# Neighbourhood attention: query and value projections laid between its sixteen items, with one pair of score banks

**Trace summary.** How to read it: one execution, slowest core, us unless ns; L and a number is a source line. 1 busy time by engine, 2 the same in 40 slices (tenths; PEclk the granted TensorE clock), 3 DMA queues, 4 the chain that set the end, 5 groups by cost and what they waited for, 6 DMA issues and landing times.

```text
span 2217.9 us, 37734 instructions
## 1 busy us (share of the span) xinstructions
PE 2179.4 (98%) x15156; PEld 1951.7 (88%) x15156; DVE 1780.8 (80%) x3512; ACT 1161.6 (52%) x2042; POOL 0.2 (0%) x4
## 2 busy tenths in 40 slices
PE   7999999999999999999999999999999999999998
PEld 7878889898889988996988897898888889979998
DVE  7888978689887898878898877577877876478898
ACT  4776556565553655558655645443222236376543
POOL 0000000000000000000000000000000000000000
PEclk9999999999999999999999999999999999999999
DMA  7426665466565566660666531015454523434663
GB/s 248 143 77 228 232 200 196 164 208 237 193 209 187 204 233 202 220 210 33 209 237 201 188 117 65 20 58 172 161 182 167 170 80 105 137 93 155 214 233 121
DMA packets 70014, 371.99 MB, mean 168 GB/s; under 512 B 7376, under 2 KB 16720, under 8 KB 38096
## 3 DMA queue, kind: packets, MB, share of 16 engines
q1 hardware_dynamic: 61328, 359.95, 47.9%
q10 hardware_dynamic: 8512, 9.63, 1.4%
HBM read 367.46 MB, written 1.05 MB: 166 GB/s over the span
## 4 chain that ended last, share of the span: by engine, by line
PE 88%; DVE 7%; ACT 3%; DMA 2%; issue 1%; ACTq 0%; DVEq 0%
PE ps L499 85%; DVE w_lo L2064 1%; DVE hid_f L2452 1%; DMA w_raw<-weights 1%; DVE hid_f L2474 1%; PE ps L780 1%; PE ps L843 1%; ACT hid_f L1587 1%; ACT hid_f L1597 1%; PE ps L827 0%; ACT w_hi L1387 0%; DVE X L2195 0%; PE ps L768 0%; DVE X L2342 0%; DVE a_both L2064 0%
## 5 line engine op out<-in xcount | busy, mean ns | idle before, releaser
L499 PE MATMUL ps<-a_both,w_hi 128*128 128x256 f32 (+1 forms) x4848 | 1052.8, 328 | 14.9 <-DVE a_both L2126 10.8
L499 PEld LDWEIGHTS ps<-a_both,w_hi 128*128 128x128 f32 x4848 | 805.6, 190 | 87.9 <-issue 13.0
L2064 DVE TENSOR_TENSOR w_lo<-w_raw,w_hi 128x1024 fp32r<-128x1024 f32 (+2 forms) x630 | 704.9, 1146 | 100.0 <-ACT w_hi L1387 82.2
L499 PE MATMUL ps<-a_both,w_lo 128*128 128x256 f32 (+1 forms) x3128 | 711.8, 292 | 0.0
L1387 ACT CAST w_hi<-w_raw 128x1024 fp32r<-128x1024 f32 (+2 forms) x434 | 400.0, 970 | 325.8 <-DMA w_raw<-weights 324.5
L499 PEld LDWEIGHTS ps<-a_both,w_lo 128*128 128x128 f32 x3128 | 520.1, 191 | 23.7
L499 PE MATMUL ps<-hid_both,w_hi 128*128 128x512 f32 (+2 forms) x2184 | 519.6, 348 | 1.1 <-DVE w_lo L2064 0.5
L499 PEld LDWEIGHTS ps<-hid_both,w_hi 128*128 128x128 f32 x2184 | 377.0, 190 | 53.3 <-issue 5.7
L499 PE MATMUL ps<-hid_both,w_lo 128*128 128x256 f32 (+2 forms) x1444 | 334.8, 304 | 0.0
L499 PEld LDWEIGHTS ps<-hid_both,w_lo 128*128 128x128 f32 x1444 | 234.1, 191 | 16.3
L1393 ACT CAST w_hi<-w_raw 128x1024 fp32r<-128x1024 f32 (+1 forms) x196 | 200.5, 1023 | 1.6 <-DMA w_raw<-weights 1.6
(11 more groups left out here) (239 smaller groups left out, 1899.8 us busy)
## 6 DMA issues: line engine op xcount, KB each, us to landing
w_raw<-weights SPq DMA_DIRECT2D x248, 1024.0 KB, 4.9
pe_sb<-weights SPq DMA_DIRECT2D x96, 512.0 KB, 5.7
w_raw<-weights SPq DMA_DIRECT2D x64, 704.0 KB, 4.0
pe_sb<-na_bias ACTq DMA_DIRECT2D x32, 128.0 KB, 2.2
X<-x_t SPq DMA_DIRECT2D x2, 512.0 KB, 7.2
X<-c_rows ACTq DMA_DIRECT2D x2, 512.0 KB, 4.1
qk<-qk ACTq DMA_DIRECT2D x4, 256.0 KB, 7.0
qk<-ctx_t ACTq DMA_DIRECT2D x1, 1024.0 KB, 5.7
```

The source lines that it names most:

```text
L499: return nc.tensor.matmul(out, stationary, moving, start=start, stop=stop)
L2064: return v.tensor_tensor(out, a, b.bitcast(F32), ALU.subtract)
```

**Timings so far.**

| what | value |
|---|---|
| time, median of 3 runs | 2218.97 us (2218.06 to 2219.67) |
| the profiled execution's own time | 2219.71 us |
| its span in the profile | 2217.9 us |
| TensorE busy | 2179.4 us, 98% of the span |
| TensorE weight loads busy | 1951.7 us, 88% |
| VectorE busy | 1780.8 us, 80% |
| ScalarE busy | 1161.6 us, 52% |
| mean granted TensorE clock | 0.997 of full speed |
| DMA | 371.99 MB, mean 168 GB/s |

**Task.**

```python
q, k, v = proj(h)          # qkv = t @ w_qkv + b_qkv, 1024 -> 3 x 16 x 64
qc, kc, vc = proj(hc)      # the context's queries are not needed here
...
s_lat = jnp.einsum('bqhd,bkhd->bhqk', q_row, k_strip).astype(jnp.float32) * scale + bias
s_lat = jnp.where(mask, s_lat, -jnp.inf)
s_ctx = jnp.einsum('bqhd,bkhd->bhqk', q_row, kc).astype(jnp.float32) * scale
p = jax.nn.softmax(jnp.concatenate([s_ctx, s_lat], -1), axis=-1).astype(v.dtype)
return jnp.einsum('bhqk,bkhd->bqhd', p, jnp.concatenate([vc, v_strip], 1))
...
out = o.transpose(1, 0, 2, 3, 4).reshape(b, s, NA_HEADS * NA_HEAD_DIM) @ w_o
```

**Change tried.** TensorE now runs one unit of queries ahead of the attention and the first of 22 pieces (a piece is one product of eight steps, a step three matmuls). The other pieces, in the order values, queries, values, and so on, are laid into the loop over the items, twelve steps behind the work of each of the first fourteen items. All pieces use one ring of two PSUM banks, and the scores one pair. The output of the attention goes where the queries were, since the operand of the projections is still read. ScalarE and VectorE split weights and take products at set places of the same loop: `na_split_unit` says which half unit is split behind which item. The stream of weights is reordered to match.

```diff
+        NA_S = (6, 7)
...
+        NA_STEP, NA_PIECES = 12, 22
+        def na_done(i):
+            return min(NA_PIECES, (KD + NA_STEP * (i + 1)) // KD)
+
+        def na_split_unit(i):
+            return {0: (1, (0, 1)), 1: (2, (0,)), 2: (2, (1,))}.get(i, (3 + (i - 4) // 2, (i % 2,)) if 4 <= i < 16 else (0, ()))
...
 (TensorE)
-                for _ in range(4):
-                    fm_unit("AA", parts(a_hi, a_lo, LAT))
...
-                pair_attention("na0", a, beside)
+                fm_unit("AA", xs)
...
+                def projections():
+                    for t in range(4):
+                        yield from value_tiles()
+                        if t < 3:
+                            yield from query_tiles()
...
+                project(KD)
+                for r in "DE":
+                    pe.wait_ge(taken[r], cnt.n[r])
+                for i in range(N + 3):
+                    if i < N:
+                        for e in "qk":
+                            pe.wait_ge(na_split[e], items[i]["tile"] + 1)
+                        wait(pe, m["s_taken"], i)
+                        pair_scores("na0", i, NA_S)
+                    if 2 <= i < N + 2:
+                        pe.wait_ge(m["p_ready"], i - 1)
+                        wait(pe, m["t_taken"], i - 2)
+                        pair_turn("na0", i - 2, PAIR_T)
+                    if i >= 3:
+                        pair_values("na0", i - 3, PAIR_O)
+                    if i < N - 2:
+                        project(NA_STEP)
+                    if i >= N - 2:
+                        out({N - 2: (0, 1), N - 1: (2, 3), N: (4, 5), N + 1: (6,), N + 2: (7,)}[i])
+                out_units(src, None, lambda: shift_mean(S), begun=1)
 (ScalarE)
+                for i in range(N + 3):
+                    if 2 <= i < N + 2:
+                        pair_copy("na0", i - 2, PAIR_T)
+                    if i < N:
+                        pair_exps("na0", i)
+                        if i + 2 < N:
+                            load_bias(i + 2)
+                    if i >= 3 and ITEMS["na0"][i - 3]["last"]:
+                        pair_high("na0", i - 3, PAIR_O)
+                    ahead_by, parts_ = na_split_unit(i)
+                    for j in parts_:
+                        split_half(first + 1 + ahead_by, j)
+                    for piece in range(na_done(i - 1), na_done(i)):
+                        if piece in queries:
+                            query(*queries[piece])
 (VectorE)
+                for i in range(N + 3):
+                    evict(range(evicted, na_done(i - 1)))
+                    evicted = max(evicted, na_done(i - 1))
+                    if i < N:
+                        pair_reduce("na0", i, NA_S, True)
+                    if 1 <= i <= N:
+                        pair_normalize("na0", i - 1)
+                    b = i - 4 if i < N else i - 3
+                    if b >= 0 and ITEMS["na0"][b]["last"]:
+                        pair_low("na0", ITEMS["na0"][b]["tile"], PAIR_O)
+                    while evicted in value_at and KD * (evicted + 1) < KD + NA_STEP * (i + 1):
+                        evict((evicted,))
+                        evicted += 1
+                    ahead_by, parts_ = na_split_unit(i)
+                    for j in parts_:
+                        split_half(first + 1 + ahead_by, j)
```

More of the change, by code:

```diff
@@ L6 @@
 import numpy as np
+import itertools
 ACT = mybir.ActivationFunctionType
@@ L389, in program, with output @@
         PAIR_SLOTS, MOBA_TURNED = 3, 7
+        NA_STEP, NA_PIECES = 12, 22
[3 more added lines that the diff above has]
+            return {0: (1, (0, 1)), 1: (2, (0,)), 2: (2, (1,))}.get(i, (3 + (i - 4) // 2, (i % 2,)) if 4 <= i < 16 else (0, ()))
+        def output(name, t, lo):
+            if name == "na0":
+                return (na_q_lo if lo else na_q_hi)[:, t, :]
+            return (a_lo if lo else a_hi)[:, t, LAT]
         def p_pair(name, i):
@@ L1362, in run_na, with value_tiles @@
-                a = parts(a_hi, a_lo, LAT)
-                for e in "qk":
-                    pe.wait_ge(na_split[e], KD)
-                pair_attention("na0", a, beside)
-                out_units(a, None, lambda: shift_mean(S), begun=1)
+                xs, src = parts(a_hi, a_lo), parts(na_q_hi, na_q_lo, slice(0, S))
+                fm_unit("AA", xs)
+                m, items = att["na0"], ITEMS["na0"]
+                N = len(items)
+                def value_tiles():
+                    u, made = start_unit("AAAA")
+                    for tt, (bank, p, (ready, _)) in enumerate(made):
+                        start_product("A", p)
+                        out = ps[:, bank, 0:KV]
+                        for k, (xh, xl) in enumerate(raw_tokens(tt)):
+                            c = slice(k * KV, (k + 1) * KV)
+                            weights_at(c)
+                            mm(out, xh, w_hi[:, u % SLOTS, c], k == 0, False)
+                            mm(out, xl, w_hi[:, u % SLOTS, c], False, False)
+                            last = mm(out, xh, w_lo[:, u % SLOTS, c], False, k == KD - 1)
+                            if k == KD - 1:
+                                last.then_inc(ready, 1)
+                            yield
@@ new lines, in query_tiles @@
+                def query_tiles():
+                    u, made = start_unit("AA")
+                    for j, (bank, p, (ready, _)) in enumerate(made):
+                        start_product("A", p)
+                        for k, x in enumerate(xs):
+                            last = fm_tile(ps[:, bank, 0:S], u % SLOTS, j * KD + k, x, k == 0, k == KD - 1)
+                            if k == KD - 1:
+                                last.then_inc(ready, 1)
+                            yield
+                def projections():
[3 more added lines that the diff above has]
+                            yield from query_tiles()
@@ new lines, in run_na, with project, out @@
+                work = projections()
+                def project(steps):
+                    for _ in itertools.islice(work, steps):
+                        pass
+                made_out = {}
+                def out(tiles):
+                    if not made_out:
+                        made_out["unit"], made_out["made"] = start_unit("AA")
+                        for _, p, _ in made_out["made"]:
+                            start_product("A", p)
+                    for k in tiles:
+                        pe.wait_ge(m["o_ready"], k + 1)
+                        for j, (bank, _, (ready, _)) in enumerate(made_out["made"]):
+                            last = fm_tile(ps[:, bank, 0:S], made_out["unit"] % SLOTS, j * KD + k, src[k], k == 0, k == KD - 1)
+                            if k == KD - 1:
+                                last.then_inc(ready, 1)
@@ L1602, in pair_high @@
                 t = ITEMS[name][b]["tile"]
-                nc.scalar.copy(a_hi[:, t, LAT], ps[:, banks[t % 2], 0:S]).then_inc(att[name]["o_hi"], 1)
+                nc.scalar.copy(output(name, t, False), ps[:, banks[t % 2], 0:S]).then_inc(att[name]["o_hi"], 1)
             def pair_attention(name, beside=None, behind=None, load_bias=None):
@@ L2013, in run_na, with query @@
                         ahead(u)
[L2014 to L2023, removed]
+                def query(k, made):
+                    bank, p, (s_, count) = made
+                    wait(act, s_, count)
+                    act.wait_ge(taken["A"], p)
+                    scaled_q = dict(scale=HD ** -0.5, bias=col("na_bq", k))
+                    nc.scalar.activation(na_q_hi[:, k, :], ps[:, bank, 0:S], ACT.Identity, **scaled_q).then_inc(na_high["q"], 1)
+                    nc.scalar.activation(q_sb[:, k, LAT], ps[:, bank, 0:S], ACT.Identity, **scaled_q).then_inc(taken["A"], 1)
                 def load_bias(i):
@@ L2028, in load_bias @@
                         act.dma_start(bias_ring[:, slot, S:2 * S], na_bias[i // 2 * 2 + e, i % 2]).then_inc(bias_loaded[slot], 16)
+                first, made = next_unit("AA")
                 for i in range(2):
                     load_bias(i)
[L2032 to L2039, removed]
+                for k in range(2):
+                    query(k, made[k])
+                queries = {}
+                for t in range(4):
+                    next_unit("AAAA")
+                    if t < 3:
+                        _, made = next_unit("AA")
+                        for j in range(2):
+                            queries[6 * t + 4 + j] = (2 * t + 2 + j, made[j])
+                N = len(ITEMS["na0"])
+                for i in range(N + 3):
[13 more added lines that the diff above has]
+                            query(*queries[piece])
                 layer_units(LAT, S, 1, True, "A")
@@ L2479, in pair_low @@
                 dve.wait_ge(att[name]["o_hi"], t + 1)
-                minus(a_lo[:, t, LAT], ps[:, banks[t % 2], 0:S], a_hi[:, t, LAT]).then_inc(att[name]["o_ready"], 1)
```

(41 more changed lines are left out.)

**Outcome.** About level: a run takes 0.18% more time than it did.

| | before | after |
|---|---|---|
| time, median of 12 runs each | 2217.86 us (2215.34 to 2221.36) | 2220.39 us (2219.09 to 2226.49) |
| ratio to before, 95% interval | | 1.0018 (1.0010 to 1.0026) |
| na stage in the trace | 136.43 us | 139.90 us |
| span of the profiled execution | 2217.9 us | 2217.3 us |

What follows compares the result with a forecast made beforehand. The prediction took TensorE to bound the kernel before and after; its terms, -4.3 + 2.8 + 2.5 + 2, gave about 3 us slower at most, taken as 1.5 us: 2220.5 us, range 2214 to 2226.

Steps and rivals of the forecast that it cites:

- waits of the transposes on the division removed: Attention: of 4.8 us for which the transposes wait for the division, some 4.3 us were expected to go.
- fourteen more crossings: TensorE going from projection to attention: 0.2 us a crossing, about 19 after and 5 before, so 2.8 us given back.
- late halves of two value units: Third and fourth value unit, later half split behind the item first needing it: 1 to 1.5 us waiting each, 2.5 in all.
- the end of the attention: Last item's output has almost no projection work left to hide it: an estimated 2 us given back.
- The first step that failed: Transposes in the attention: nearly all of their 4.8 us of waits for the division would go, some 4.3 us.
- The second step that failed: Sum of all terms: about 3 us slower at most, taken as 1.5 us as some waits overlap slack.

**Why the prediction was right in its time and wrong in two steps.**

The main cause of the loss is two kinds of waiting that the change brings to TensorE: the late half of two value units is split behind the very item that needs it, 1.9 us, and at the end of the attention VectorE splits weights of the output projection ahead of the last divisions while the last item's output has no work left to hide it, 1.8 us. With both put right in the changed kernel, by earlier splits and another order of the last output tiles, the stage went from 139.90 to 136.14 us, against 136.43 before, and the time to 0.9991 of before (0.9979 to 1.0002); the interleaving itself is worth 0.3 us.

The prediction was 2220.5 us, between 2214 and 2226, and the time is 2220.39. Its terms against what was measured, in us (a crossing is a change of TensorE from the projection to the attention):

| term | predicted | measured | from |
|---|---|---|---|
| waits of the transposes on the division removed | -4.3 | -3.0 | scores to values in thirteen items: 21.1 us before, 18.1 after |
| fourteen more crossings | +2.8 | about +2.5 | 14 x 0.18 in the changed kernel's trace |
| late halves of two value units | +2.5 | +1.9 | splits one item earlier |
| the end of the attention | +2 | +1.8 | splits out of the end 1.1, the rest with another order of the output tiles |
| sum | +3, taken as +1.5 | +3.2 | the stage in the trace grew by 3.47, so 0.3 stays open; 4.0 (2.2 to 5.8) by the times |

That the time was met to 0.1 us is luck: the forecast added 1.5 us, half of its own sum, to a median of 2218.97 us, and the median before is 2217.86 over twelve runs. The loss of 0.18% lies just inside the band of 0.2% that was given the highest chance, and its interval reaches beyond it.

- That TensorE bounds the attention before the change as it does the projections, so that no large hole is there to be filled, was right. The projections took VectorE and ScalarE from 9.49 and 10.00 busy us of 10 to 6.60 and 6.07, and this was worth next to nothing, because TensorE was as full as they were.
- The first step that failed is the size of the removable waits. The trace before put waits on the division ahead of eleven sets of transposes, 4.8 us in all, one of 1.20 us and the others of 0.29 to 0.53, and nearly all of it was counted as lost time. But TensorE needs time between scores and transposes in any case: with the probabilities long ready, the transposes' loads began at once, while by its modelled end the last product of the scores still ran, and then took 0.81 us instead of 0.64. In most items scores and transposes fell only from about 1.47 or 1.52 us to 1.39. Of the 3.0 us that were gained, 1.6 lie in the first two items alone, which took 2.06 and 2.36 us before.
- The price of a crossing was right: twelve steps of projection between two items took 4.50 us where 36 loads at 0.12 us are 4.32, so 0.18 us. So an item with its crossing takes 2.60 us of TensorE beside its projection, against 2.49 to 2.55 in most items before, though its waits are gone. With one crossing more in each of twelve items and no late splits, the stage took 140.91 us instead of 136.14, 0.33 us for each item and one wait of 0.95 us on a query product. The Trainium skill, in "TensorEngine Tiling (Array Packing)" under "Key Properties", says that changing the tiling mode drains TensorE; the traces fit this, with a pause in the weight loads at every change of shape, of 0.07 to 0.36 us by its kind. The page gives no figure for it.
- The late splits were right in mechanism and a little smaller: 0.84 us of waiting in the weight loads at each of the two units, and 1.93 us less stage with the splits one item earlier.
- The end was right in size by luck, 1.8 us against 2, for its cause was only half named. The output of the last item with nothing to hide it is a wait of 1.17 us, and another order of the last output tiles got 0.7 us of it back. The other part is waits of the last two transposes on the division, 0.73 and 0.60 us, which the prediction did not see. They vanished when no weight was split behind the last two items, and the stage fell by 1.11 us.
- The second step that failed is the last one: "as some of these waits overlap slack, I take 1.5 us". Hardly anything overlapped. The waits on the late halves, on the last divisions and on the last output are 4.2 us in the trace, and the stage fell by 3.76 us when they were removed. So the plain sum of 3 was nearer to 3.5 than the 1.5 that was taken.

**What to carry to other kernels.**

When TensorE is the bound, laying work of another engine's stage beside its own gains only that part of a wait that goes beyond what TensorE needs at the place anyway: compare the length of the same steps with and without a wait, not the idle time that the profile puts before an instruction. Count the changes of matmul shape that an interleaving adds, and look for preparations (splits, evictions) that now fall into the very step that needs them; moving those one step earlier was worth 1.9 us here, more than the interleaving. A discount of the bounding engine's waits for slack needs a reason of its own: here the waits came out of the stage nearly whole, 3.8 of 4.2 us.

**What the runs showed of the hardware that was not expected.**

- A change between matmul shapes pauses TensorE's weight loads by an amount that depends on its kind: 0.13 us from the projection (128 rows) to the scores (64 rows), 0.07 from the transposes (64 rows) to the product with the values (64 columns), 0.17 from the values to the projection, and 0.36 from the scores to the projection; the scores and the transposes, which share a shape, have 0.05 between them. From the values to the scores, in the kernel before, the profile puts eleven pauses down as waits on the row maximum, 1.9 us in all; but each is 0.17 us long, as where nothing is waited for, so they are the change of shape.
- With the projection behind each item laid in two halves, one right after the scores and one after the values, and with the late splits left in, TensorE waited 2.99 us twice, and the granted clock was 0.79 in the stretch of 5 us in which the first wait ends and 0.87 in the next, 0.70 and 0.95 around and behind the end of the second. In single microseconds it was 0.50, the lower of its two levels (1.2 GHz), from 1943 to 1946 us, a microsecond after TensorE had taken up work again. After the waits of 0.84 us of the changed kernel it stayed at 1.00.
- The spread between executions of one kernel goes with the clock: of the twelve of the changed kernel, those with a mean granted clock of 0.995 or 0.996 took 2224.40 to 2226.49 us, those with 0.997 or 0.998 took 2219.09 to 2223.54. A difference of 2 us is seen sooner in the length of the stage than in the times.
